# Two mixers of a fused two-block transformer kernel: half of the first token block's query products ahead of the delta rows' turns, and the convolution's second sums one round later

### What does this kernel compute?

```
def hybrid_mixer(x, ...):
    proj = x @ w_in
    p_conv, p_q, p_k, p_v, p_dn, p_z, p_b, p_a = split_projection(proj)

    c_lin, c_gate = jnp.split(p_conv, 2, axis=-1)
    c = c_lin * jax.nn.sigmoid(c_gate)
    c = depthwise_conv(c, conv_dw) + conv_dw_b
    c = jax.nn.silu(layer_norm(c, conv_ln_g, conv_ln_b))
    y_conv = c @ conv_pw

    q = apply_rope(p_q...); k = apply_rope(p_k...); v = p_v...
    y_diff = differential_attention(q, k, v, lam, diff_subln_g, lambda_init)

    y_dn = gated_deltanet_bidir(p_dn, p_z, p_b, p_a, dn_conv, dn_a_log, dn_dt_bias, dn_norm_g)

    return jnp.concatenate([y_conv, y_diff, y_dn], axis=-1) @ w_o
```

### Which lines change?

Three edits, in both mixers (the functions are called with l = 0 and 1).

First, in TensorE's front: the first 4 of the 8 products that make the queries of token block 0 are issued ahead of the 12 turns of the delta rows; the other 4 come directly behind the turns. The first half waits for the ring slot and for cx_out, and no longer for gz_in and z_act, since its bank is now 5 and not 3.

Second, two banks trade places for that: the queries of block 0 go to bank 5 (VectorE's copy reads it there), and the first kq_turn goes to bank 3 (ScalarE's copy reads it there). TensorE waits for q_dve at the start of the second stage.

Third, in mixer_conv on TensorE: one more yield ahead of the mean of the squares, so that this piece and the product with pw behind it each come one round later.

```
                     sums(bank[3 + t][:, 256:272], rows_of(ba, t, 16)).then_inc(proj.sem)
+                e.wait_ge(*ring_in(at + 3))
+                e.wait_ge(*cx_out(l))
+                w = slot(at + 3)
+                sums(bank[5][:, :], rows_of(w, 0, 512)[0:4], stop=False)
                 for t in range(2):
                     for g, nj in ((0, 4), (4, 2)):
                         b = (7, 0, 1, 2)[2 * t + g // 4]
                         e.wait_ge(*dn_silu(l, g + nj - 1))
                         turn(bank[b], [dn[:, g + j, tok(t)] for j in range(nj)]).then_inc(dn_turn.sem)
-                e.wait_ge(*ring_in(at + 3))
+                sums(bank[5][:, :], rows_of(w, 0, 512)[4:8], start=False).then_inc(q_rows.sem)
                 e.wait_ge(*gz_in(l))
                 e.wait_ge(*z_act(l))
-                w = slot(at + 3)
-                for t in range(2):
-                    sums(bank[3 + t][:, :], rows_of(w, t, 512)).then_inc(q_rows.sem)
-                e.wait_ge(*cx_out(l))
+                sums(bank[4][:, :], rows_of(w, 1, 512)).then_inc(q_rows.sem)
                 e.wait_ge(*sg_out(l))
                 for t in range(2):
                     e.wait_ge(*kq_unit(l, t))
-                    turn(bank[5 + t], [dnr[:, t, tok(j)] for j in range(4)]).then_inc(kq_turn.sem)
+                    turn(bank[(3, 6)[t]], [dnr[:, t, tok(j)] for j in range(4)]).then_inc(kq_turn.sem)
...
                 sums(bank[7][:, 0:256], [(C("mean256"), cc_[:, j, :]) for j in range(2)]).then_inc(cv_sum.sem)
+                yield
                 yield
                 yield
                 e.wait_ge(*cv_sq(l))
...
                 e.wait_ge(*kq_out(l))
+                e.wait_ge(*q_dve(l))
                 done = set()
...
-                e.tensor_copy(qkr[:, 0, 0:512], bank[3][:, :]).then_inc(q_dve.sem)
+                e.tensor_copy(qkr[:, 0, 0:512], bank[5][:, :]).then_inc(q_dve.sem)
...
-                    copy(kq[:, :, tok(t)], view(bank[5 + t][:, :], 4, 128)).then_inc(kq_out.sem)
+                    copy(kq[:, :, tok(t)], view(bank[(3, 6)[t]][:, :], 4, 128)).then_inc(kq_out.sem)
```

### What does the profiler show before the change?

One profiled execution on the slowest core, in us unless ns is written; L12 is line 12 of the kernel. 1 busy time (PEld: TensorE's weight loads), 2 busy tenths in 40 slices (PEclk: granted clock), 3 DMA queues, 4 the chain that ended last, 5 costly groups with the idle time before them and its releaser, 6 DMA issues.

```text
span 2046.9 us, 25252 instructions
## 1 busy us (share of the span) xinstructions
PE 1970.6 (96%) x9922; PEld 1569.8 (77%) x9922; DVE 1504.7 (74%) x1829; ACT 1086.1 (53%) x1148; POOL 84.0 (4%) x78
## 2 busy tenths in 40 slices
PE   8989999999889989999999999999999999999997
PEld 7569588877478578788788878787787775759997
DVE  4667654445675588788999999899989986637666
ACT  1233143322132077576777768687777762634554
POOL 0130000000220000000100000000100000000000
PEclk9999999999899899999999999999999999999999
DMA  8200274443100099899999999899999992325450
GB/s 346 83 1 1 87 304 170 161 170 124 42 1 1 8 423 395 311 358 373 327 375 373 391 357 384 343 373 405 384 352 385 378 366 89 124 105 204 174 197 21
DMA packets 65153, 484.32 MB, mean 237 GB/s; under 512 B 9856, under 2 KB 12928, under 8 KB 13824
## 3 DMA queue, kind: packets, MB, share of 16 engines
q1 hardware_dynamic: 65024, 482.59, 61.7%
HBM read 481.51 MB, written 1.05 MB: 236 GB/s over the span
## 4 chain that ended last, share of the span: by engine, by line
PE 80%; DVE 11%; ACT 4%; issue 3%; DMA 1%; POOL 1%; SPq 0%; ACTq 0%; DVEq 0%; POOLq 0%
PE bank L756 13%; PE bank L1127 11%; PE bank L1129 11%; PE bank L1128 11%; PE bank L1132 9%; PE bank L1133 9%; PE bank L959 5%; DVE e_lo L2189 3%; PE bank L763 2%; ACT e_hi L2735 2%; PE bank L1389 2%; PE bank L920 2%; DVE b_arena L1704 1%; PE bank L1418 1%; DVE b_X L1710 1%
## 5 line engine op out<-in xcount | busy, mean ns | idle before, releaser
L2189 DVE TENSOR_TENSOR e_lo<-b_ring,e_hi 128x2048 fp32r<-128x2048 f32 (+1 forms) x407 | 913.7, 2277 | 165.4 <-ACT e_hi L2735 164.6
L2735 ACT ACTIVATE e_hi<-b_ring 128x2048 fp32r<-128x2048 f32 (+1 forms) x407 | 759.2, 1905 | 134.4 <-PE bank L1133 87.7
L1132 PE MATMUL bank<-e_hi,e_x 128*128 128x512 f32 x560 | 235.6, 421 | 1.9 <-DVE e_th L2193 1.1
L1133 PE MATMUL bank<-e_lo,e_x 128*128 128x512 f32 x560 | 219.3, 392 | 0.0
L1127 PE MATMUL bank<-e_hi,e_x 128*128 128x512 f32 (+1 forms) x416 | 163.1, 392 | 9.9 <-DVE e_lo L2189 9.8
L1129 PE MATMUL bank<-e_hi,e_x 128*128 128x512 f32 (+1 forms) x416 | 160.7, 386 | 0.0
L1128 PE MATMUL bank<-e_lo,e_x 128*128 128x512 f32 (+1 forms) x416 | 160.6, 386 | 0.0
L1127 PE MATMUL bank<-e_hi,e_th 128*128 128x512 f32 x352 | 138.7, 394 | 0.4 <-DVE e_tl L2193 0.4
L1128 PE MATMUL bank<-e_lo,e_th 128*128 128x512 f32 x352 | 137.3, 390 | 0.0
L1129 PE MATMUL bank<-e_hi,e_tl 128*128 128x512 f32 x352 | 137.2, 390 | 0.0
L756 PE MATMUL bank<-b_ring,b_XT 128*128 128x512 f32 (+1 forms) x320 | 128.7, 554 | 1.5 <-issue 1.5
(11 more groups left out here) (303 smaller groups left out, 3280.3 us busy)
## 6 DMA issues: line engine op xcount, KB each, us to landing
b_ring<-in_moe_w SPq DMA_DIRECT2D x336, 1024.0 KB, 7.2
b_ring<-in_ffn_w SPq DMA_DIRECT2D x15, 2048.0 KB, 8.3
b_ring<-in_w_in SPq DMA_DIRECT2D x14, 2048.0 KB, 8.6
b_ring<-in_w_up SPq DMA_DIRECT2D x12, 2048.0 KB, 8.3
b_ring<-in_w_down SPq DMA_DIRECT2D x6, 2048.0 KB, 8.4
b_ring<-in_w_o SPq DMA_DIRECT2D x4, 2048.0 KB, 8.1
b_gain<-in_gains SPq DMA_DIRECT2D x6, 1024.0 KB, 4.8
b_ring<-in_w_out SPq DMA_DIRECT2D x2, 2048.0 KB, 8.1
```

The lines of the kernel that those rows point to most:

```text
L1132: e.matmul(out, both, bh, start=first, stop=False)
L1133: return e.matmul(out, both, bl, start=False, stop=last)
L2189: e.tensor_tensor(lo, raw, r32(hi), ALU.subtract).then_inc(lo_dve.sem)
L2735: return e.activation(out, x, ACT.Copy)
```

### How long did it take before?

| | us |
|---|---|
| median of 3 runs | 2042.38 |
| lowest and highest of them | 2040.71, 2054.93 |
| the profiled execution | 2048.74 |
| its span, first to last instruction | 2046.9 |
| TensorE busy in it | 1970.6 (96%) |
| VectorE busy | 1504.7 (74%) |
| ScalarE busy | 1086.1 (53%) |
| GpSimd busy | 84.0 (4%) |

### What happened to the run time?

New time over old: 0.9946, so faster.

| | kernel before | changed kernel |
|---|---|---|
| median of 11 runs each, us | 2045.90 | 2035.64 |
| lowest, highest | 2040.71, 2054.93 | 2029.71, 2041.12 |
| ratio, 95% interval | | 0.9946, 0.9930 to 0.9962 |
| the profiled execution | 2048.74 | 2033.08 |
| its span | 2046.9 | 2031.3 |

The change makes the kernel 0.54% faster, 0.38 to 0.70%, which is 11.0 us of 2045.9. The forecast was 10.6 us, or 0.52%, and the time 2035.64 lies in the range of 2023 to 2041. The forecast of 2031.8 was 3.8 us low for the most part because three runs of the kernel before gave 2042.4 and eleven give 2045.9.

The account below looks back on a forecast made before the run. PE bounds the kernel, so a change pays only where PE waits or runs at low clock; 7.44 + 6.16 us gained less 2.96 gives 10.6, from 2042.4 to 2031.8 us, range 2023 to 2041.

Parts of the forecast that it names:

- What bounds the front: Front of both mixers: VectorE's chain, without the query products, sets when the kq turns start, so that start stays put.
- forecast gain of edit 1 in the chain: Front: four query products ahead of the delta turns end the queries earlier but gain 0 in the chain.
- about 3.5 us: Front, both mixers: PE's forecast idle time ahead of the kq turns, instead of 1.16 and 2.84 us.
- The price of the longer wait: Behind the first mixer's front: low clock slows kq turns and key products, +2.96 us; 0 in the second mixer.
- Edit 2: Bank swap and added wait for q_dve at the second stage: claimed to cost 0.
- The mean of squares a round later: Second stage: PE's wait for POOL gives way to a shorter one; gain 4.55 us first mixer, 3.27 us second.
- the clock falls at the new waits: Rival, second stage: new 1.3 us waits also drop the clock, cutting the gain to 6.3 us, 2036.1 us; chance 0.15.
- The product with pw: Ahead of the scores: this product moves behind them and fills later waits, worth 2.89 us in each mixer.
- this tail is held by something else: Rival: POOL's masks or ScalarE's tables hold the scores' chain; gain only 6.8 us, 2035.6 us; chance 0.09.
- The sum: Both mixers: -4.5 us in the first, -6.2 us in the second, together -10.6 us, reaching the program's end; chance 0.60.
- no fall in the first front: Rival, first mixer: the clock doesn't fall behind the longer wait; gain 13.6 us, 2028.8 us; chance 0.13.
- the clock stays low: Rival, first mixer: low clock lasts from the front to POOL's place; slower by 13.0 us, 2055.4 us; chance 0.03.

Follow-up runs that it names:

- e2_front_only: The changed kernel without the added yield, so only the early query products and the bank swap on the kernel before; ratio to the kernel before 1.0013.
- e7_square_first: The kernel before with one other edit: POOL's weave takes the convolution's square ahead of the rotary's products; ratio to the kernel before 0.9957.
- e1_round_only: The kernel before with only the added yield ahead of the mean of the squares; ratio to the kernel before 0.9946.
- e3_pw_early: The changed kernel with the product with pw back in its old round, ahead of the scores; ratio to the kernel before 0.9971.

### Why was the prediction right, and where it was not?

**What bounds the front** was right to a hundredth: from the small gate products to the kq turns it is 20.67 us before and 20.68 after, between 20.58 and 20.69 in every kernel whose VectorE order is the old one, and between 17.54 and 17.67 where the taps come early. The forecast gain of edit 1 in the chain, 0, holds, and the wait of "about 3.5 us" is 3.68. That the later turns of the delta rows cost nothing holds by the same number.

**The price of the longer wait**, +2.96 us in the first mixer, came to 2.60 us against the profiled kernel before: kq turns 1.94 - 1.17 = 0.77 and key products 5.50 - 3.67 = 1.83. In the second mixer it is 0.0, as forecast. Between the profiled executions the term is right within 0.4 us, and e2_front_only, with 2.4 us for the same two rows, agrees. What the step "the longer wait has a price" had wrong is the row it starts from: it took the first front's 1.16 us, with fast key products behind, as what the old front does. Of four first fronts with the old order two are like that (before, e7_square_first). In e1_round_only the old front waits 2.85 us and pays too, and against it the edit costs only 0.9 us (mixer of 79.76 against 78.84). So the price is between 0.9 and 2.6 us in the first mixer, by which kind of execution stands on the other side, and nothing in the second. The times don't narrow it: e2_front_only is 0 to 0.26% slower, 0 to 5.3 us.

**Edit 2** cost nothing, and PE shows no wait for the copy of the queries.

**The mean of squares a round later.** Forecast 5.04 - 1.0 + 0.51 = 4.55 us. From the start of the keys to the rotary turns it is 36.48 us before and 33.27 after; with the 1.83 us that the slower keys take put aside, 5.04. The next rotary turns follow 6.58 us behind instead of 6.32, where -0.51 and +1.0 had made me expect 6.81; the mean of squares costs 0.86. Together 4.78. The second mixer: 37.81 to 34.23, 0.13 of slower keys aside, 3.71 - 0.26 = 3.45, where 3.27 was said. A part of this term is a low stretch that is not equally long in every execution: in e2_front_only the value products behind the wait for POOL took 4.29 us, and against that execution the first mixer's term would be 1.4 us smaller. The rival that the clock falls at the new waits did not come: none of the two at 1.36 and 1.38 us.

**The product with pw.** From the second rotary turns to the inverse's step on b_ring it is 19.64 us before and 16.56 after: 3.08 us (3.09 in the second), for a forecast of 2.89. e3_pw_early shows it by itself. The rival that this tail is held by something else falls.

**The sum.** 4.78 + 3.08 - 2.60 = 5.3 us and 3.45 + 3.09 - 0.0 = 6.5 us, 11.8 in the traces; the times say 11.0, forecast 10.6. The gain reaches the end of the program. That it came in so close is partly luck: each term of the second stage was 0.2 us too small, and the sizes of the two clock terms of the first mixer (the price in the front, the low stretch behind the wait for POOL) are those of one profiled execution each. By the experiments the third edit alone should have been forecast near the same time, and I had put it 3 us lower. Of the other rivals, "no fall in the first front" and "the clock stays low" fell: the low stretch behind the first front is 6.9 us by the window's 0.51 over 7 us, and ends there.

### What carries over to other kernels?

Where PE waits behind a chain of another engine, work moved into that wait's lead gains nothing; look instead for an idle gap of the other engine ahead of its chain and move what it does later into it (3.2 us of taps won 0.64% here, more than the whole change). In a woven order a delay of one piece moves every piece behind it, so price each of them: here the one behind was worth 6.2 us and the one that was meant 8.2 us. And before a fast row is taken for the normal case, look whether a slow one ahead of it has used up the wait, and read the same place in more than one execution.

### What did the runs show of the hardware?

The granted clock falls behind some waits and not behind others of the same length. This is what the two mixers of the ten profiled kernels show:

| wait of PE, us | ahead of | clock low behind it |
|---|---|---|
| 3.67 to 3.69 | kq turns | 6 of 6 |
| 2.84, 2.85 | kq turns | 4 of 4 |
| 2.42 to 2.45 | mean of the squares (for POOL) | 4 of 4 |
| 1.91, 1.92 | inverse's step on b_ring | 1 of 8 |
| 1.34 to 1.38 | rotary turns | 0 of 12 |
| 1.16, 1.27 | kq turns | 0 of 2 |
| 1.01 | kq turns | 1 of 2 |
| 0.66, 0.67 | last delta turns, old front | 2 of 8, both in the first mixer |
| 0.55 | kq turns | 0 of 4 |

The one case at 1.92 us is the first mixer of e7_square_first, where PE's mean granted clock is 0.66 from 136 to 141 us; the prediction had taken waits of 1.91 us as free of a fall. It lies behind the landmark, so the table of the experiments does not hold it. One fall costs PE between 1.7 and 3.0 us around the kq turns: key products of 5.10 to 6.59 us instead of 3.67, and turns of up to 1.94 instead of 1.17. What decides between two equal waits no run here shows.

A multiply of VectorE with both inputs in SBUF (128x1024, f32) took 1.23 us by itself and 2.05 us where a product of GpSimd had started 0.06 us ahead of it.
